# x ahead of the conditioning weights on one queue, four projection units accumulated in the opening, short tiles between long ones, and the last down products half by half

## What was changed

Four parts, as the diff shows them:

- The small vectors, 17 loads that TensorE turned into columns before, arrive as columns in one load. x moves from ScalarE's queue to SyncE's, behind that load and ahead of the weights.
- Four units (tiles 12, 4, 5, 6) are packed as two groups of 1 MB, one for each half of k, each behind four groups of `ada_w`. The four accumulate side by side in banks 2 to 5, k by k: k 0 to 3 between the products with `ada_w`, k 4 to 7 behind them, units 12 and 4 first. ScalarE and VectorE split them in pairs. x is copied by both engines in turn, and fewer constant products stand between.
- The tiles behind them come in the order 7, 13, 8, 0, 1, 9, 2, 3, 10, 11, where 13 and 0 to 3 are the short ones; the gate's sigmoid comes behind the low-rank products. VectorE makes the low parts of all nine RWKV units.
- The last three groups of the down product are multiplied first for one half of the output columns, then for the other, in a bank each, and VectorE takes the halves as they finish.

```diff
+OPEN_UNITS = (12, 4, 5, 6)
...
-    for blk in OPEN_BLOCKS:
-        for k0 in (0, 4):
-            group("ada", [(ada[:, k0:k0 + 4, 512 * blk:512 * (blk + 1)], 0, 512)], 4, 512)
-    for c0, names in ((1536, (12, 13)), (512, (4, 5)), (768, (6, 7)), (0, (0, 1)), (256, (2, 3)), (1024, (8, 9)),
-                      (1280, (10, 11))):
-        g = group("in", [(win[:, :, c0:c0 + 256], 0, 256)], KD, 256)
...
+    for half in range(2):
+        for blk in OPEN_BLOCKS[2 * half:2 * half + 2]:
+            for k0 in (0, 4):
+                group("ada", [(ada[:, k0:k0 + 4, 512 * blk:512 * (blk + 1)], 0, 512)], 4, 512)
+        g = open_weights(4 * half)
+    tiles += [("rw", x, g, (0, P)) for x in OPEN_UNITS]
+    for names in ((7, 13), (8, 0), (1, 9), (2, 3), (10, 11)):
+        g = group("in", [(rw(x), P * m, P) for m, x in enumerate(names)], KD, 256)
...
-        DVE_UNITS = 1
+        DVE_UNITS = sum(i < 2 * 7 for i in units)
...
-            for name, r0, n in rows:
-                sp.dma_start(vrows[r0:r0 + n, :], a[name].rearrange("(r p) -> r p", p=P)).then_inc(sem("ld_vec"), 16)
+            sp.dma_start(vectors[:], a["vectors"]).then_inc(sem("ld_vec"), 16)
...
+            for t in range(4):
+                sp.dma_start(xtok[:, t, :], xsrc[:, t, :]).then_inc(sem(f"ld_x{t}"), 16)
...
+            def open_units(ks, us):
+
+                for k in ks:
+                    pe.wait_ge(sem("h_split"), k + 1)
+                    for u in us:
+                        pe.wait_ge(sem("open_lo"), 2 * (k // 4) + u // 2 + 1)
+                        hi, lo = (open_part(k // 4, u, low)[:, k % 4, :] for low in (False, True))
+                        pe.matmul(ps[2 + u], hi, hhi[:, k, :], start=k == 0, stop=False)
+                        pe.matmul(ps[2 + u], hi, hlo[:, k, :], start=False, stop=False)
+                        q = pe.matmul(ps[2 + u], lo, hhi[:, k, :], start=False, stop=k == KD - 1)
...
+            open_row(0)
+            for d in range(4):
                 x_tile(d)
-            pe.wait_ge(sem("xt_copied"), 5)
-            for b in range(len(OPEN_BLOCKS)):
-                open_row(2 * b)
-                if b:
-                    mod_col(b - 1)
-                if b >= 2:
-                    constant_products(3, 2)
-                open_row(2 * b + 1)
-            constant_products(2, 2)
-            mod_col(len(OPEN_BLOCKS) - 1)
-            constant_products(5, 2)
+            open_row(1)
+            for d in range(4, KD):
+                x_tile(d)
+            open_row(2)
+            mod_col(0)
+            open_row(3)
+            mod_col(1)
...
+            constant_products(4, 6)
+            open_units((0,), range(OPEN))
+            open_row(4)
+            open_units((1,), range(OPEN))
+            open_row(5)
+            open_units((2,), range(OPEN))
+            open_row(6)
+            mod_col(2)
+            open_row(7)
+            open_units((3,), (0, 1))
+            mod_col(3)
+            open_units((3,), (2, 3))
+            constant_products(3, 6)
+            open_units(range(4, KD), (0, 1))
+            open_units(range(4, KD), (2, 3))
...
+                if t < NF // 2 - LAST_DOWN:
+                    down_half(t, 0)
+                    down_half(t, 1).then_inc(sem("down_part"), 1)
+            for half in range(2):
+                for t in range(NF // 2 - LAST_DOWN, NF // 2):
+                    q = down_half(t, half)
                 q.then_inc(sem("down_part"), 1)
...
-            act.wait_ge(sem("rw_mixed"), 2)
-            act.activation(GL, GL, ACT.Sigmoid)
...
             for half in range(2):
+                dve.wait_ge(sem("down_part"), NF // 2 - 3 + half + 1)
                 x2 = X2[:, half, 0:OWN_COLS]
```

More of the change, by code:

```diff
@@ L133, in ada_group, with open_weights @@
         return group("ada", [(ada[:, :, 256 * j:256 * (j + 1)], 0, 256)], KD, 256)
[L135 to L140 removed]
+    rw = lambda x: win[:, :, RW_COL + P * x:RW_COL + P * (x + 1)]
+    def open_weights(k0):
+        return group("open", [(np.stack([rw(x)[:, k0:k0 + 4, :].reshape(P, 4 * P) for x in OPEN_UNITS], 1), 0, 4 * P)], OPEN, 4 * P)
+    for half in range(2):
[6 more added lines that the diff above has]
+        g = group("in", [(rw(x), P * m, P) for m, x in enumerate(names)], KD, 256)
         tiles += [("rw_window" if x == 13 or x < 4 else "rw", x, g, (P * m, P * m + P)) for m, x in enumerate(names)]
@@ L253, in trunk @@
         PAD = sb("padded", [P, 4, T])
+        scope = ExitStack()
+        sb("below_open", [P, 31, T], c=scope)
+        open_hi = sb("open_hi", [P, OPEN, 4 * P], F32R, c=scope)
+        open_lo = sb("open_lo", [P, OPEN, 4 * P], F32R, c=scope)
+        scope.close()
         arena = sb("arena", [P, 47, T])
@@ L364, in trunk @@
         POOL_KEYS = 5
-        N_OPEN = 2 * len(OPEN_BLOCKS)
+        OPEN_ADA = [g for g, x in enumerate(groups) if x[0] == "ada"][:2 * len(OPEN_BLOCKS)]
+        OPEN_GROUPS = [g for g, x in enumerate(groups) if x[0] == "open"]
+        IN_PAD = OPEN_GROUPS[1]
         units = [i for i, t in enumerate(tiles) if t[0] in ("rw", "f", "i", "ckv", "kr")]
@@ L377, in trunk, with prior @@
         TAIL = [flat(arena[:, 4 * i:4 * i + 4, :]) for i in range(TAIL_SLOTS)]
-        DVE_UNITS = 1
+        DVE_UNITS = sum(i < 2 * 7 for i in units)
         def lowered(u):
-            return ("w_lo_early", u + 1) if u < DVE_UNITS else ("w_lo", u + 1 - DVE_UNITS)
+            return ("w_lo_early", u + 1 - OPEN) if u < DVE_UNITS else ("w_lo", u + 1 - DVE_UNITS)
+        def prior(u):
+            return units[1] if u < OPEN + 2 else units[u - 2]
         release = {}
-        for g in range(N_OPEN):
-            release[g] = ("mod_row", g + 1)
+        for r, g in enumerate(OPEN_ADA):
+            release[g] = ("mod_row", r + 1)
         two_group = 0
         for i, (kind, arg, g, cols) in enumerate(tiles):
+            if i < OPEN:
+                continue
             if i in unit_of and release.get(g, ("w_lo",))[0].startswith("w_lo"):
@@ L404, in trunk, with ring_no @@
             release[g] = ("down_part", g - G_DOWN + 1)
+        def ring_no(g):
+            return g - len(EARLY) - (g > IN_PAD)
         slot, landed, holder, reuse = {}, {}, {}, {}
@@ L411, in trunk @@
                 continue
+            if g == IN_PAD:
+                slot[g], landed[g] = flat(PAD), ("landed_pad", 16)
+                continue
             if g < G_TAIL:
-                s = (g - len(EARLY)) % BASE_SLOTS
+                s = ring_no(g) % BASE_SLOTS
             else:
@@ L430, in trunk @@
         for g in range(G_TAIL):
-            if g >= len(EARLY):
-                s = (g - len(EARLY)) % BASE_SLOTS
+            if g >= len(EARLY) and g != IN_PAD:
+                s = ring_no(g) % BASE_SLOTS
                 latest = max(latest, last_tile.get(holder.get(s), -1))
@@ L445, in split_part, with open_part @@
             return buf[:, u % 2, 0:KD * (m1 - m0)].rearrange("p (k n) -> p k n", k=KD)
+        def open_part(p, u, low):
+            buf = (wlo if low else whi)[:].rearrange("p a b -> p (a b)") if p == 0 else (open_lo if low else open_hi)[:].rearrange("p a b -> p (a b)")
+            return buf.rearrange("p (u k n) -> p u k n", u=OPEN, k=4)[:, u]
         def freed(i):
@@ L574, in _ @@
                         continue
-                    pool.wait_ge(sem("w_hi"), u + 1)
-                    if u >= 2:
-                        pool.wait_ge(sem("tile_ready"), units[u - 2] + 1)
+                    pool.wait_ge(sem("w_hi"), u + 1 - OPEN)
+                    pool.wait_ge(sem("tile_ready"), prior(u) + 1)
                     pool.tensor_tensor(split_part(wlo, u, i), by_k(g)[:, :, m0:m1], split_part(whi, u, i).bitcast(F32),
@@ L734, in constant_products, with open_row @@
                 for _ in range(n):
[L735 to L740, removed]
+                    pe.matmul(ps[b][:, 2 * P:4 * P], ident, const[:, 0:2 * P], start=True, stop=True)
+            def open_row(r):
+                g, b, half = OPEN_ADA[r], r // 2, r % 2
+                if r == 0:
                     pe.wait_ge(sem("small_set"), 2)
@@ L782, in rw_tile @@
                 products(i, 0, KD, tile_bank(i))
-            for i in range(6):
+            for i in range(OPEN, 6):
                 rw_tile(i)
+            pe.wait_ge(sem("rw_mixed"), OPEN)
             pe.wait_ge(sem("ld_lora"), 32)
@@ L1165, in _, with down_half @@
             turn_up(UP_TILES - 1)
+            LAST_DOWN = 3
+            def down_half(t, half):
+                for k in range(2):
+                    q = own_rows(ps[6 + half][:, 0:OWN_COLS], GLU[:, 2 * t + k, :], by_k(G_DOWN + t)[:, k, 512 * half:512 * half + 512],
+                                 t + k == 0, t == NF // 2 - 1 and k == 1)
+                return q
             for t in range(NF // 2):
@@ L1199, in stage @@
                     act.wait_ge(sem(landed[g][0]), landed[g][1])
-                    if u >= 2:
-                        act.wait_ge(sem("tile_ready"), units[u - 2] + 1)
```

(116 more changed lines are left out.)

64 lines of the change are left out of this document (31 added, 33 removed).

## The program it belongs to

```python
mod = (silu(c) @ ada_w + ada_b).reshape(B, 6, D)      # D = 1024; shift, scale, gate, twice
sh1, sc1, g1, sh2, sc2, g2 = ...
h = rmsnorm(x) * (1 + sc1) + sh1                      # x is 512 x 1024
u = h @ w_in                                          # all branches' columns side by side
o_a = rwkv7(u[:, :1792]);  o_b = hgrn2(...);  o_c = latent_attention(...)
x = x + g1 * (sum_i sigmoid(gate_i) * (o_i @ P_i)) @ w_out
h = rmsnorm(x) * (1 + sc2) + sh2
x = x + g2 * w_down(silu(conv_g) * conv_v)            # conv of h @ w_up; 2816 features
return rmsnorm(x) * final_norm_w
```

## Where the time went without the edit

| what | value |
|---|---|
| time, median of 3 | 547.01 us (545.77 to 548.94) |
| the profiled execution | 545.25 us; span of its slowest core 543.2 us |
| TensorE busy, share of the span | 492.7 us, 91% |
| VectorE, ScalarE, GpSimd busy | 276.2, 172.2, 46.6 us |
| chain that ended last | PE 70%, DVE 12%, ACT 7%, DMA 5%, issue 3% |
| HBM read | 107.48 MB, 198 GB/s over the span |

### One profiled run, no edit

One profiled execution on the slowest core, in us unless ns is written; L12 is line 12 of the kernel. 1 busy time (PEld: TensorE's weight loads), 2 busy tenths in 40 slices (PEclk: granted clock), 3 DMA queues, 4 the chain that ended last, 5 costly groups with the idle time before them and its releaser, 6 DMA issues.

```text
span 543.2 us, 14976 instructions; the slowest of 8 cores (533.1 to 543.2 us)
## 1 busy us (share of the span) xinstructions
PE 492.7 (91%) x6712; PEld 348.0 (64%) x6712; DVE 276.2 (51%) x602; ACT 172.2 (32%) x309; POOL 46.6 (9%) x30
## 2 busy tenths in 40 slices
PE   0797999899998999899989988999799899999994
PEld 0446867677866786677667745767455566767662
DVE  0648585883653464335435652595855221554431
ACT  4364343313322342234322502244744111211110
POOL 0002440240003000300020002000200000000000
PEclk9999999999997999799999999999999999999998
DMA  8996732424257226722672258006839999999970
GB/s 226 335 346 246 196 132 84 148 80 157 80 202 265 80 80 232 236 80 81 203 266 80 95 201 324 4 1 136 282 154 310 328 336 343 338 342 335 325 296 19
DMA packets 24758, 108.70 MB, mean 200 GB/s; under 512 B 8540, under 2 KB 11126, under 8 KB 12535
## 3 DMA queue, kind: packets, MB, share of 16 engines
q1 hardware_dynamic: 23975, 105.52, 57.5%
q10 hardware_dynamic: 720, 2.23, 1.5%
HBM read 107.48 MB, written 0.26 MB: 198 GB/s over the span
## 4 chain that ended last, share of the span: by engine, by line
PE 70%; DVE 12%; ACT 7%; DMA 5%; issue 3%; SPq 1%; DVEq 0%; ACTq 0%
PE bank L684 12%; PE bank L629 7%; PE bank L689 7%; PE bank L631 5%; PE bank L630 5%; DMA wring<-in_weights 5%; PE bank L638 4%; PE bank L605 4%; PE bank L889 2%; PE bank L852 2%; PE bank L613 2%; PE bank L868 2%; PE bank L989 1%; PE bank L746 1%; SPq L498 1%
## 5 line engine op out<-in xcount | busy, mean ns | idle before, releaser
L629 PE MATMUL bank<-hhi,whi 128*128 128x512 f32 (+1 forms) x152 | 64.1, 421 | 8.3 <-DVEq L1706 4.0
L579 POOL TENSOR_TENSOR wlo<-wring,whi 128x1024 fp32r<-128x1024 f32 (+1 forms) x18 | 42.7, 2382 | 290.2 <-ACT whi L1204 290.2
L631 PE MATMUL bank<-hhi,wlo 128*128 128x512 f32 (+1 forms) x152 | 59.6, 392 | 0.0
L630 PE MATMUL bank<-hlo,whi 128*128 128x512 f32 (+1 forms) x152 | 59.5, 391 | 0.0
L684 PE MATMUL bank<-arena,late 128*64 128x256 f32 x352 | 41.4, 383 | 0.6 <-issue 0.6
L629 PEld LDWEIGHTS bank<-hhi,whi 128*128 128x128 f32 (+1 forms) x152 | 28.2, 185 | 15.9 <-DVEq L1706 4.6
L1204 ACT ACTIVATE whi<-wring 128x1024 fp32r<-128x1024 f32 (+1 forms) x19 | 19.2, 1031 | 56.3 <-PE bank L631 25.4
L684 PEld LDWEIGHTS bank<-arena,late 128*64 128x64 f32 x352 | 24.2, 137 | 13.8 <-issue 3.3
L631 PEld LDWEIGHTS bank<-hhi,wlo 128*128 128x128 f32 (+1 forms) x152 | 28.1, 185 | 6.8
L638 PE MATMUL bank<-hwin,wring 128*128 128x128 f32 (+1 forms) x240 | 31.0, 280 | 1.1 <-ACT arena L1237 1.1
L630 PEld LDWEIGHTS bank<-hlo,whi 128*128 128x128 f32 (+1 forms) x152 | 28.3, 186 | 4.8
(11 more groups left out here) (359 smaller groups left out, 896.6 us busy)
## 6 DMA issues: line engine op xcount, KB each, us to landing
wring<-in_weights SPq DMA_DIRECT2D x61, 1024.0 KB, 7.0
arena<-in_weights SPq DMA_DIRECT2D x34, 1024.0 KB, 21.1
arena<-in_x ACTq DMA_DIRECT2D x4, 512.0 KB, 7.7
wring<-in_weights SPq DMA_DIRECT2D x1, 768.0 KB, 7.0
gate<-in_ada_b SPq DMA_DIRECT2D x4, 128.0 KB, 7.6
arena<-in_mla_w_uq SPq DMA_DIRECT2D x2, 256.0 KB, 4.3
arena<-in_mla_w_ukv SPq DMA_DIRECT2D x2, 256.0 KB, 5.3
const<-in_const_f SPq DMA_DIRECT2D x1, 401.0 KB, 9.2
```

The costliest lines, as they stand in the source:

```text
L579: pool.tensor_tensor(split_part(wlo, u, i), by_k(g)[:, :, m0:m1], split_part(whi, u, i).bitcast(F32), ALU.subtract).then_inc(sem("w_lo"), 1)
L629: pe.matmul(o, hi[:, k, :], hhi[:, k, :], start=k == 0, stop=False)
L630: pe.matmul(o, hi[:, k, :], hlo[:, k, :], start=False, stop=False)
L631: q = pe.matmul(o, lo[:, k, :], hhi[:, k, :], start=False, stop=k == depth - 1)
```

## Timing with the edit

New time over old: 1.0106, so slower.

The changed kernel takes 553.0 us (median of 13 runs) against 547.27 us for the kernel before, run beside it: a ratio of 1.0106, 95% interval 1.008 to 1.0132. It is slower by 5.7 us, where 538.5 us was forecast. The profiled execution of the change has a span of 552.5 us on its slowest core (543.2 us before).

What follows compares the result with a forecast made beforehand. The weights' arrival was taken to bound the opening, TensorE the rest. Opening savings of 9 to 10 us, less losses, left 7 to 8; with 0.7 at the end, about 8.5: 538.5 us, 533.5 to 544 in 8 of 10 cases.

Steps and rivals of the forecast that it cites:

- I trust the later stages, where TensorE is nearly always busy, to hand this on: Stages behind the opening: TensorE is nearly always busy, so the opening's gain of 7 to 8 us is handed on.
- The opposite way that the prediction named: RWKV stage: VectorE, 80% busy and given every low part, becomes the bound, near 550 us; 6% for slower by over 0.5%.
- The opening: Opening: TensorE does real work under the weights' loads, 9 to 10 us less before losses, 7 to 8 us gained.
- The wait of 1.8 us ahead of the second unit: Opening: TensorE's wait before the second unit goes, 1.8 us gained.
- The drop of 17 small loads: Opening: without these loads the stream and the transposes, which end at 25.4 us, should start 3 to 4 us sooner.
- Constants: Opening: constants cost 0.24 us each; of 26, 7 stay, worth 4.6 us.
- Idle time to be replaced: Opening: half of four units, 10.4 us of matmuls, moves forward and replaces TensorE's idle time and constants.
- The second half of h (k 4 to 7): Opening: last group lands near 41 us, second half of k goes at VectorE's pace; new wait of perhaps 2 us.
- VectorE's four more low parts: Stage behind the opening: VectorE, busy 8 of 10 us, takes four more low parts; 1 us more may be lost.
- The end: End: the first half's two VectorE steps of 0.42 us go under the second half's matmuls, 0.7 us gained.

## Afterwards

### Why the prediction was wrong

The prediction was that the opening gains 7 to 8 us, the end 0.7 us, that the later stages hand this on, and that the kernel takes 538.5 us. It took 5.7 us more than before instead of 8.5 us less.

**The main cause of the outcome is the new order of the tiles behind the opening.** It puts the units (full-length tiles) 8 and 9 among the short tiles 0 to 3. Behind the short tiles VectorE has to do a key norm of about 7 us, decay sums, and the operands of the first pair products ("hats"). Now it comes to the key norm with only two units of TensorE's work (11 us) left where four were (besides the short tile 3, in both), and mixes tile 10 some 6 us after TensorE has finished it. TensorE then waits 7.0 us for VectorE ahead of the first pair product, where it waited 0.5 us before, and its granted clock is 0.50 for 4 us after that idle time. Put into the kernel before by itself, this order, with the places of the decay sums and the key norm that go with it, made the same wait of 7.0 us and moved the pair products from 118.1 to 124.2 us; the median span rose by 7.5 us. Taken out of the changed kernel alone, it brought the wait down to 0.5 us and the median span (over all cores whose mean clock was at least 0.965) from 546.6 to 537.75 us. Giving VectorE's low parts back to GpSimd left the wait at 7.0 us.

With the order put back the median span is 0.8 us below that of the kernel before, not 8.5: the order explains why the kernel became slower, and the opening, below, why the forecast would have missed without it too.

- **"I trust the later stages, where TensorE is nearly always busy, to hand this on": this step failed.** TensorE busy for 10 of 10 us says only that VectorE was in time, not by how much. It was in time by 0.8 us: so long VectorE idled in the kernel before until tile 10, which the first pair products wait for, was done. With the new order it was 6.1 us late. The order of the tiles was in the diff, and the sum gave it no term. The opposite way that the prediction named, VectorE as the bound of the RWKV stage, near 550 us, is the nearest to what came (a wait of 7.0 us, more than the opening gave, and 553.0 us), though not for the reason it gave, the low parts.
- **The opening: 7 to 8 us forecast, 1.7 us measured** up to the products behind the first six tiles (the low-rank products). The wait of 1.8 us ahead of the second unit did go. The terms that were mis-sized:
  - The drop of 17 small loads was to start the stream of loads and the transposes 3 to 4 us sooner: it was 1.0 us. x's last quarter lands at 12 to 13 us in both kernels, and the first group of conditioning weights at 15 to 17 us in both. The small loads were short beside the 2 MB of x, and by the times of issue they kept the weights out of x's way; with x moved to its own queue in the changed kernel (tile order put back) x landed at 23.1 us.
  - Constants: "there were 26 and 7 stay, worth 4.6 us" compares two different things. The 26 are instructions; the 7 are products of two instructions each, so 14 stay, and at 0.24 us each that is 2.9 us. Measured, the constants went from 6.6 to 5.0 us on the slowest core of each profile, 1.6 us, since 8 of the 14 ran at a granted clock of 0.50 (3.57 us for eight).
  - Idle time to be replaced: from the first conditioning product or transpose to the low-rank products TensorE waited 4.5 us before and 5.9 us after (the same two cores). The work moved forward filled the old gaps, and new ones came: 2.4 us for ScalarE ahead of the second column sum, 1.4 us for VectorE ahead of the second pair of units in k 0, 0.8 us ahead of the last column sum, 0.9 us ahead of k 4.
  - The second half of h (k 4 to 7) was taken to wait for the load near 41 us, at a price of 2 us. It waits for TensorE's queue: the units stand before the last conditioning products, the last column sum comes at 52.3 us instead of 41.4, and k 4 starts at 57 us. Yet with those products put first (and the order of the tiles put back), the low-rank products came 3.0 us later still: TensorE then idled 2.0 and 1.4 us on the loads and ran at a granted clock of 0.50 from 40.5 to 50.6 us. The interleaving is worth 3.0 us. The last conditioning group, one group (3 us of loading) behind its old place, landed at 41.3 to 42.5 us where it landed at 36.5 to 38.9; that this takes most of the rest is an estimate from these times and was not tested.
- **VectorE's four more low parts, "1 us more": not seen.** By the edit there are five behind the opening. From the low-rank products to the last tile it is 39.4 us with them on VectorE and 39.8 us with them on GpSimd (medians over the cores). VectorE's busy time fell, 276.2 to 271.6 us. A step of 0.48 us on 128x512 (the key times its factor) took 2.09 us in the kernel before, while GpSimd made a low part beside it. GPSIMD Engine Reference, section Specifications, of the Trainium skill lists GpSimd's SBUF interfaces as shared with VectorE, with contention for VectorE's instructions in a 2-port performance mode or with two SBUF inputs. The traces agree for a scan, which has two inputs in SBUF: 2.28 us in the changed kernel where it takes 1.22 us elsewhere. A TENSOR_SCALAR with one large input took 2.50 us instead of 0.55; in which mode it ran no row tells. Both lie beside a GpSimd instruction. They make 3.0 us of the stretch that ends in the wait, but GpSimd work lay beside VectorE in this stretch before, too (a scan of 2.90 us).
- **The end: 0.7 us forecast, 0.8 us measured** on the slowest core. This term was right.
- **The clock** had no term. The idle time cost 7 us once, and behind it the way from the first to the second group's pair products, in part at 0.50, was 1.4 us longer. TensorE: Matmul & The Clock Gate of the Trainium skill, section What's actually happening, says that the default state is the throttled one and that activity releases it; the trace agrees, with 1.00 before the wait and 0.50 for the 4 us behind it.

What stays open: from the second head group to the output projection the median of the changed kernel loses another 2.4 us, in stretches of lower clock that lie at other places on each core. With one profile of each kernel I can't tell whether the change makes them; the kernel before with the new order alone lost nothing there (256.9 us against 257.4). The spans also follow the earlier points only within some 3 us: with the key norm moved forward the first pair product came 3.6 us later than in the change, and the median span was the same. So the 7.0 us of the wait are sure, the 8.9 us of the span less so. Whether opening and end alone, with the order put back, beat the kernel before isn't settled either: their median span is 0.8 us below it, but the slowest cores of their four runs, a pair at a lower clock in each, took 553.6 to 556.8 us.

### What to carry to other kernels

Before trusting that time saved early is handed on, look at every place where the bound engine waits for a second engine, however shortly, and at how long the second idles ahead of it (0.8 us here). A reordering in front of such a place needs a sum of its own for the second engine: what it must do behind its last input, against what the first has left. Put the tile whose result starts the longest chain on another engine first, and leave the long, self-contained work of the bound engine for last, to cover it. Removing small loads from a queue gained 1.0 us of 3 to 4 here, since the start waited for x, which landed no sooner. And when a count comes from rows of a profile and another from the program, check that both count the same thing.

### What the runs showed of the hardware

- With x's loads of 0.5 MB on one queue and weights of 1 MB on another, the queues took turns: x's quarters landed at 6.6, 13.4, 18.1 and 23.1 us, with a group of weights after each of the first three (11.5, 16.5, 21.4 us). By itself in front on one queue, x landed at 6.8 to 12.1 us.
- TensorE at a granted clock of 0.50 took 1.94 us for eight matmuls of 32x512 that took 1.07 us at 1.00. In that run (conditioning products first) the clock was 0.50 from 30.3 to 33.6 us, behind an idle stretch of 2.4 us; 1.00 from 33.7 to 40.4; and 0.50 again from 40.5 to 50.6 us, when TensorE had waited 2.0 us for a load and stood in a second such wait of 1.4 us, with short products between. The fall in the RWKV stage of the changed kernel came in one wait of 7.0 us.
- VectorE beside GpSimd (which takes 2.3 to 2.6 us for a low part in these rows): 2.0 to 2.7 us for a TENSOR_SCALAR of 128x512 that takes 0.48 us alone, 2.2 to 2.9 us for a scan that takes 1.22.
- A pair of neighbouring cores was granted 0.81 of the clock through the feed-forward stage, while the other two cores of its die were at 1.00 (460 to 480 us of the changed kernel with the tile order put back).
